# A hybrid decoder step on eight cores: the seam between the first feed-forward pass and the input projection, rearranged by thirds

## The diff under test

The squares' class is replaced by one that also holds the high and low parts of `h` and the weight stream of the projection from before the feed-forward's end. Beside the last down pass ScalarE makes the high parts of thirds 2 and 1 and twelve of the 24 squares; GpSimd adds these and splits the first weight block; VectorE makes the eight low parts of third 2 in place of additions. In `project`, unit 0 runs third by third, with the sums of thirds 2 and 1 behind the products of each; ScalarE makes the other squares and the high parts of third 0, VectorE the low parts of thirds 1 and 0 and the second weight block's low part. The last sum stands behind the first third of unit 1. Units 0 and 1 take the thirds in the order 2, 1, 0, unit 2 in the order 1, 0, 2.

```diff
-class NextNorm:
...
+class Bridge:
...
+    def __init__(self, s, slots, rstd, x, gains, ones, eps_col, sq):
+        self.h = s.sb("h", [P, KC, 2, T], F32R)
+        self.w = ProjectStream(s, slots)
+        self.end = s.at
+        self.rstd, self.x, self.gains, self.ones, self.eps_col, self.sq = rstd, x, gains, ones, eps_col, sq
+        self.squared, self.added, self.h_hi_done, self.h_ready, self.summed, self.logged, self.ready = [
+            s.sem(n) for n in ("nrm_squared", "nrm_added", "h_hi_done", "h_ready", "fac_summed", "fac_logged", "fac_ready")]
 
...
+        pool.memset(self.rstd[:, :], 0.0).then_inc(self.added, 1)
+
+    def square(self, act, at, c):
+        n = KC * at + c
+        if n >= 1:
+            act.wait_ge(self.added, n)
+        act.activation(self.sq[:, c % 2, :], self.x[:, c, third(THIRD_ORDER[at])], ACT.Square).then_inc(self.squared, 1)
+
+    def add(self, eng, at, c):
+        n = KC * at + c
+        part = third(THIRD_ORDER[at])
+        eng.wait_ge(self.squared, n + 1)
+        eng.wait_ge(self.added, n + 1)
+        eng.tensor_tensor(self.rstd[:, part], self.rstd[:, part], self.sq[:, c % 2, :], ALU.add).then_inc(self.added, 1)
+
+    def high(self, act, at, c):
+        part = third(THIRD_ORDER[at])
+        act.activation(self.h[:, c, 0, part], self.x[:, c, part], ACT.Copy, scale=self.gains[:, 1, c:c + 1]).then_inc(self.h_hi_done, 1)
+
+    def low(self, dve, at, c):
+        part = third(THIRD_ORDER[at])
+        dve.wait_ge(self.h_hi_done, KC * at + c + 1)
+        dve.scalar_tensor_tensor(self.h[:, c, 1, part], self.x[:, c, part], self.gains[:, 1, c:c + 1], self.h[:, c, 0, part].bitcast(F32),
+                                 ALU.mult, ALU.subtract).then_inc(self.h_ready, 1)
+
+    def sum(self, pe, bank, at):
+        pe.wait_ge(self.added, 1 + KC * (at + 1))
+        pe.matmul(bank[:, 0:TH], self.ones, self.rstd[:, third(THIRD_ORDER[at])], start=True, stop=True).then_inc(self.summed, 1)
+
+    def log(self, act, bank, at):
+        part = third(THIRD_ORDER[at])
+        act.wait_ge(self.summed, at + 1)
+        act.activation(self.rstd[:, part], bank[:, 0:TH], ACT.Ln, bias=self.eps_col, scale=1.0 / D).then_inc(self.logged, 1)
+
+    def root(self, act, at):
+        part = third(THIRD_ORDER[at])
+        act.wait_ge(self.logged, at + 1)
+        act.activation(self.rstd[:, part], self.rstd[:, part], ACT.Exp, scale=-0.5).then_inc(self.ready, 1)
+
+
+BRIDGE_SQUARES = 12
+
...
+def third_order(n):
+
+    return THIRD_ORDER if n < 2 else (1, 0, 2) if n == 2 else (0, 1, 2)
...
         @block.gpsimd
         def _(pool):
...
-            nrm.clear(pool)
-            for at, b in enumerate(THIRD_ORDER):
-                for c in range(0, KC, 2):
-                    nrm.add_part(pool, at, b, c)
+            bridge.clear(pool)
+            for n in range(BRIDGE_SQUARES):
+                bridge.add(pool, n // KC, n % KC)
+                if n == KC - 1:
+                    bridge.w.split_lo(pool, 0)
...
@@ -804,10 +833,15 @@
                 group(i, 1, True)
             group(0, GROUPS - 1, False)
             act.wait_ge(mid_ready, 6 * GROUPS)
-            for at, b in enumerate(THIRD_ORDER):
+            act.wait_ge(gu_done, steps_before(GROUPS - 2, 1, N_STEPS))
+            for at in range(NB - 1):
                 for c in range(KC):
                     act.wait_ge(x_final, KC * at + c + 1)
-                    nrm.square_part(act, x[:, c, third(b)], at, b, c)
+                    bridge.high(act, at, c)
+                    if KC * at + c < BRIDGE_SQUARES:
+                        bridge.square(act, at, c)
+                    if at == 0 and c == 3:
+                        bridge.w.split_hi(act, 0)
 
         @block.vector
         def _(dve):
@@ -1017,9 +1051,8 @@
                     add(0, GROUPS - 1, c, b, n).then_inc(x_final, 1)
                     dve.wait_ge(x_final, n + 1)
                     dve.sem_inc(free[n % 6], 1)
-                    if n >= 2 and n % 2:
-                        nrm.add_part(dve, (n - 2) // KC, THIRD_ORDER[(n - 2) // KC], (n - 2) % KC)
-            nrm.add_part(dve, NB - 1, THIRD_ORDER[NB - 1], KC - 1)
+                    if n >= KC and n % 2:
+                        bridge.low(dve, 0, (n - KC) // 2)
...
 
         @block.sync
         def _(sp):
-            slots.take_over(sp, w.raw_loaded)
...
         @block.gpsimd
         def _(pool):
             turns.zero_old(pool)
-            for n in range(POOL_SPLITS):
+            for n in range(BRIDGE_SQUARES, NB * KC - 2):
+                bridge.add(pool, n // KC, n % KC)
+            pool.wait_ge(w.lo_done, 2)
+            for n in range(2, POOL_SPLITS):
                 w.split_lo(pool, n)
...
@@ -1266,14 +1299,16 @@
 
             def unit(n):
                 pe.wait_ge(w.lo_done, n + 1)
-                for b in range(NB):
-                    if n:
-                        pe.wait_ge(bank_free[b], n)
+                for at, b in enumerate(third_order(n)):
+                    pe.wait_ge(bank_free[b], n)
                     for k in range(KC):
                         mm = third_product(n, b, k)
                     mm.then_inc(w.unit_done, 1)
-                    if b == 0 and 4 <= n < 4 + H:
+                    if at == 0 and 4 <= n < 4 + H:
                         head_b(n - 4)
+                    if at == 0 and n == 1:
+                        pe.wait_ge(bridge.logged, 1)
+                        bridge.sum(pe, sums[0], 2)
...
                 mm.then_inc(sq_summed, 1)
 
-            for b in range(NB):
-                fac.sum(pe, sums[b], b)
             pe.wait_ge(w.lo_done, 1)
-            for k in range(KC):
-                pe.wait_ge(h_ready, k + 1)
-                for b in range(NB):
+            for at, b in enumerate(THIRD_ORDER):
+                for k in range(KC):
+                    pe.wait_ge(bridge.h_ready, KC * at + k + 1)
                     mm = third_product(0, b, k)
-                    if k == KC - 1:
-                        mm.then_inc(w.unit_done, 1)
+                mm.then_inc(w.unit_done, 1)
+                if at < 2:
+                    bridge.sum(pe, sums[at], at)
             unit(1)
...
-            h_high(0)
-            w.split_hi(act, 0)
-            for k in range(1, 5):
-                h_high(k)
-            for b in range(NB):
-                fac.log(act, sums[b], b)
-            fac.root(act)
-            for k in range(5, KC):
-                h_high(k)
             w.split_hi(act, 1)
+            for c_at in range(KC):
+                if c_at < KC // 2:
+                    bridge.square(act, 1, KC // 2 + c_at)
+                else:
+                    bridge.square(act, 2, c_at - KC // 2)
+                bridge.high(act, 2, c_at)
+            bridge.log(act, sums[0], 0)
+            bridge.log(act, sums[1], 1)
+            bridge.root(act, 0)
+            bridge.root(act, 1)
+            for c_at in range(KC // 2, KC):
+                bridge.square(act, 2, c_at)
             w.split_hi(act, 2)
+            bridge.log(act, sums[0], 2)
+            bridge.root(act, 2)
             act.wait_ge(cons_loaded, 32)
             act.activation(na[:, :], hp[:, 1:2], ACT.Exp).then_inc(prep_act, 1)
...
@@ -1430,15 +1466,18 @@
         def _(dve):
             dve.memset(pre[:, :, 0:GP], 0.0).then_inc(pads_zero, 1)
             dve.memset(per_token[:, :, :, :], 0.0).then_inc(pads_zero, 1)
-            for k in range(KC):
-                dve.wait_ge(h_hi_done, k + 1)
-                dve.scalar_tensor_tensor(h[:, k, 1, :], x[:, k, :], gains[:, 1, k:k + 1], h[:, k, 0, :].bitcast(F32),
-                                         ALU.mult, ALU.subtract).then_inc(h_ready, 1)
-            dve.wait_ge(fac.ready, NB)
+            for at in (1, 2):
+                for c_at in range(KC):
+                    bridge.low(dve, at, c_at)
+                if at == 1:
+                    w.split_lo(dve, 1)
+            bridge.add(dve, 2, KC - 2)
+            bridge.add(dve, 2, KC - 1)
             ch = Chain(vec)
             dve.wait_ge(cons_loaded, 32)
-            for b in range(NB):
-                dve.wait_ge(w.unit_done, b + 1)
+            for at, b in enumerate(THIRD_ORDER):
+                dve.wait_ge(bridge.ready, at + 1)
+                dve.wait_ge(w.unit_done, at + 1)
                 dve.tensor_tensor(raw[0][:, third(b)], bank[b][0:2 * H, 0:TH], rstd[0:2 * H, third(b)], ALU.mult).then_inc(bank_free[b], 1)
...
-                for b in range(NB):
-                    dve.wait_ge(w.unit_done, NB * n + b + 1)
+                for at, b in enumerate(third_order(n)):
+                    dve.wait_ge(w.unit_done, NB * n + at + 1)
...
+        sq_end = Scope(nc, ctx, "gap", x_end + 4 * P * KC // 2).sb("sq_end", [P, 2, TH])
+        bridge = Bridge(Scope(nc, ctx, "brg", base), slots, rstd, x, gains, ones[:, :], eps_col, sq_end)
```

(39 more changed lines are left out.)

## What the kernel has to compute

```python
def layer(x, ...):
    x = x + 0.5 * swiglu(rmsnorm(x, n_f1), f1_g, f1_u, f1_d)
    h = rmsnorm(x, n_mix)
    proj = h @ w_in
    sc_b, sc_c, sc_x, qkv_pre, a_raw, b_raw, z, gate_a, gate_b = split_columns(proj)
    ...  # short convolution, gated DeltaNet
    x = x + merged @ w_o
    x = x + 0.5 * swiglu(rmsnorm(x, n_f2), f2_g, f2_u, f2_d)
    return x, ...

def rmsnorm(x, g):
    xf = x.astype(jnp.float32)
    y = xf * lax.rsqrt(jnp.mean(xf * xf, axis=-1, keepdims=True) + EPS)
    return (y * g.astype(jnp.float32)).astype(x.dtype)
```

## Baseline

| what | value |
|---|---|
| time, 2 runs | 1507.45 and 1640.26 us |
| the profiled execution: its own time | 1506.32 us |
| its span (slowest core; all cores 1492.9 to 1504.5) | 1504.5 us |
| TensorE (PE) busy | 1438.8 us, 96% |
| VectorE (DVE) busy | 767.9 us, 51% |
| ScalarE (ACT) busy | 477.8 us, 32% |
| GpSimd (POOL) busy | 491.2 us, 33% |
| PE busy from 759 to 763 us | 0.51 of 4.00 us |
| PE busy from 800 to 830 us | 30.00 of 30.00 us |

### One profiled run, no edit

One profiled execution on the slowest core, in us unless ns is written; L12 is line 12 of the kernel. 1 busy time (PEld: TensorE's weight loads), 2 busy tenths in 40 slices (PEclk: granted clock), 3 DMA queues, 4 the chain that ended last, 5 costly groups with the idle time before them and its releaser, 6 DMA issues. The chain is left out here.

```text
span 1504.5 us, 24519 instructions; the slowest of 8 cores (1492.9 to 1504.5 us)
## 1 busy us (share of the span) xinstructions
PE 1438.8 (96%) x9864; PEld 1404.0 (93%) x9864; DVE 767.9 (51%) x1489; ACT 477.8 (32%) x818; POOL 491.2 (33%) x450
## 2 busy tenths in 40 slices
PE   3999999999999999999989999997989999999997
PEld 3999999999999999999979899997989988989997
DVE  6764454635444453544567776764865542331211
ACT  5423222232322313232475665212232224312001
POOL 1234344353434435343543232392572322000000
PEclk9999999999999999999989999998999998999999
DMA  6001110110111011021110233547646542389980
GB/s 198 21 29 57 57 57 29 56 57 29 61 52 57 29 56 57 29 75 38 57 59 29 85 100 99 153 159 211 193 116 189 172 132 77 113 237 330 328 297 15
DMA packets 95808, 157.85 MB, mean 105 GB/s; under 512 B 25424, under 2 KB 62672, under 8 KB 95696
## 3 DMA queue, kind: packets, MB, share of 16 engines
q1 hardware_dynamic: 95696, 156.28, 33.1%
HBM read 140.67 MB, written 15.59 MB: 104 GB/s over the span
## 5 line engine op out<-in xcount | busy, mean ns | idle before, releaser
L421 POOL TENSOR_TENSOR ffn_w_lo<-g_w_raw,ffn_w_hi 128x512 fp32r<-128x512 f32 x190 | 251.3, 1336 | 312.1 <-ACT ffn_w_hi L693 311.5
L600 PE MATMUL ffn_bank<-ffn_h,ffn_w_hi 128*128 128x352 f32 x976 | 316.7, 324 | 3.5 <-DVE ffn_h L838 2.0
L602 PE MATMUL ffn_bank<-ffn_h,ffn_w_lo 128*128 128x352 f32 x976 | 316.2, 324 | 0.0
L601 PE MATMUL ffn_bank<-ffn_h,ffn_w_hi 128*128 128x352 f32 x976 | 314.7, 322 | 0.0
L600 PEld LDWEIGHTS ffn_bank<-ffn_h,ffn_w_hi 128*128 128x128 f32 x976 | 184.2, 189 | 5.0 <-DVE ffn_h L838 2.5
L602 PEld LDWEIGHTS ffn_bank<-ffn_h,ffn_w_lo 128*128 128x128 f32 x976 | 185.9, 190 | 0.0
L601 PEld LDWEIGHTS ffn_bank<-ffn_h,ffn_w_hi 128*128 128x128 f32 x976 | 184.1, 189 | 0.2 <-issue 0.2
L693 ACT ACTIVATE ffn_w_hi<-g_w_raw 128x512 fp32r<-128x512 f32 x190 | 115.1, 626 | 210.7 <-PE ffn_bank L194 78.8
L192 PE MATMUL ffn_bank<-ffn_mid_hi,ffn_w_hi 128*128 128x352 f32 x528 | 171.2, 324 | 2.6 <-POOL ffn_w_lo L421 1.7
L193 PE MATMUL ffn_bank<-ffn_mid_lo,ffn_w_hi 128*128 128x352 f32 x528 | 169.9, 322 | 0.0
L194 PE MATMUL ffn_bank<-ffn_mid_hi,ffn_w_lo 128*128 128x352 f32 x528 | 169.9, 322 | 0.0
(11 more groups left out here) (296 smaller groups left out, 2194.6 us busy)
## 6 DMA issues: line engine op xcount, KB each, us to landing
late_late_raw<-in_w_in SPq DMA_DIRECT2D x56, 512.0 KB, 4.4
g_w_raw<-in_ffn_w_gate SPq DMA_DIRECT2D x22, 512.0 KB, 4.3
g_w_raw<-in_ffn_w_down SPq DMA_DIRECT2D x22, 512.0 KB, 4.2
g_w_raw<-in_ffn_w_up SPq DMA_DIRECT2D x21, 512.0 KB, 4.1
g_w_raw<-in_w_in SPq DMA_DIRECT2D x17, 512.0 KB, 4.8
scratch_kv<-prj_out SPq DMA_DIRECT2D x16, 528.0 KB, 2.8
fin_w_ring<-in_ffn_w_gate SPq DMA_DIRECT2D x16, 512.0 KB, 19.4
fin_w_ring<-in_ffn_w_up SPq DMA_DIRECT2D x16, 512.0 KB, 19.6
```

What stands on the lines that cost most here:

```text
L421: pool.tensor_tensor(self.lo[:, k, :, :], self.source(i, g, pair, name), self.hi[:, k, :, :].bitcast(F32), ALU.subtract).then_inc(self.lo_ ...
L600: pe.matmul(bank[k][:, 0:TH], w_hi, hi, start=first and kc == 0, stop=False, skip_group_check=True)
L601: pe.matmul(bank[k][:, 0:TH], w_hi, lo, start=False, stop=False, skip_group_check=True)
L602: mm = pe.matmul(bank[k][:, 0:TH], w_lo, hi, start=False, stop=kc == KC // 2 - 1, skip_group_check=True)
```

## Measured

Slower: a run takes 0.57% more time than it did.

The kernel takes 1515.01 us (median of 11 runs) with the change and 1506.82 us (median of 10) without it, on the same chip. The ratio is 1.0057, with a 95% interval of 1.0045 to 1.007: 7 to 10.5 us slower, within the 2% that counts as the same.

What follows compares the result with a forecast made beforehand. TensorE was taken as the engine everything waits for, short of work. The first block's gain of 5 to 6 us is lost at its reads, the third block starts some 6 us later: 1513 us, range 1501 to 1521.

Steps and rivals of the forecast that it cites:

- the pace given to VectorE and GpSimd side by side: Between first block and its reads: GpSimd's additions pace eight squares and high parts until 771 us; VectorE's two additions precede its reads.
- TensorE has no slack behind the third block: Behind the third projection block: TensorE cannot make up the third block's start, forecast some 6 us later.
- First product at about 762.3 us, 6.4 earlier: Projection's start: block's end no longer waits for GpSimd's 0.93 us additions; first product at about 762.3 instead of 768.7 us.
- Eight squares and high parts, paced by GpSimd's additions, until 771: Between the first block and its reads: eight squares and high parts run at the pace of GpSimd's additions until 771.
- First block done at 775 to 776.5, 5 to 6 us earlier: First projection block: runs by thirds, low parts just ahead, and ends near 775 to 776.5 us, 5 to 6 us earlier.
- The gain lost at the reads: Between first block and reads: squares, two logarithms, two roots with 1.28 us table loads and VectorE's two additions lose the gain.
- Its bank (bank 2) free at about 780: At the first block's reads: bank 2 comes free at about 780, so TensorE idles 4 us or more there.
- Last read at 789 to 791: First block's last read: third sum behind a third of the second block, logarithm, root, two table loads; was 783.26 us.
- From there to the third block 13.8 us: From the last read's end to the third block's first product: 13.8 us as in the old chain, so start at 803 to 805.
- The loss: Third block's start: 803 to 805 us, some 6 us later, with no TensorE slack behind it.
- The other side: First block's reads: if they came as early as the block, about 6 us won, time 1501 us; no separate chance given.

## Afterwards

### Why the prediction was right in its direction, and where it missed

The forecast was a slower kernel, 1513 us, some 6 us lost; 1515.01 was measured, 8.2 us above the kernel before. The main cause is one that it named: the last of three sums stands, on TensorE, behind the first third of the second projection block. The logarithm of that sum waits 5.33 us for it, and the last read of the first projection block ends 51.41 us after GpSimd's clear of the sums instead of 43.51. The decay rates hang on that read, and the third block on the decay rates: it starts 8.39 us later. With this sum alone put back ahead of the second block, the third block came 5.9 us earlier than with the change; with the late sum alone put into the kernel before, it came 7.4 and 8.2 us later in two profiles.

The step that failed is the pace given to VectorE and GpSimd side by side, and with it the early end of the first block. Below, times without "after the clear" are on the clock of the profile before, where the clear lies at 740.05 us; times of after are medians of its eight cores, moved to that clock.

- TensorE has no slack behind the third block: the medians agree. From the third block to the end the two kernels need 700.9 and 700.8 us.
- First product at about 762.3 us, 6.4 earlier: the mechanism was right, the size was not. It came at 764.5, 4.2 earlier. TensorE began the last product of the down pass 19.15 us after the clear before and 19.26 with the change, but VectorE's last addition to `x` ended 2.1 us later. The low parts (the fp32 remainder of `h` behind its high part), which stand where VectorE had additions of squares of 0.53 us each, took 1.0 to 2.28 us while GpSimd worked and 0.58 once it rested. The old kernel's additions of squares had gone by turns between the two engines, and VectorE's kept their 0.53 us.
- Eight squares and high parts, paced by GpSimd's additions, until 771: on the profiled core ScalarE ended them at 774.0, and GpSimd's eighth addition ended at 775.9. The eight additions took 10.09 us.
- First block done at 775 to 776.5, 5 to 6 us earlier: this step failed. TensorE ended it at 780.1, 2.9 us earlier. VectorE's sixteen low parts and the weight split ahead of the reads took 14.8 us beside GpSimd's additions, and 9.2 us with those additions cut to 8 columns.
- The gain lost at the reads, through the squares, logarithms, roots and VectorE's two additions: right. The first read began 42.31 us after the clear, 0.18 later than before, though the block had ended 2.9 earlier; with the additions narrow it came only 2.1 us earlier.
- Its bank (bank 2) free at about 780: that first read, which frees it, began at 782.4, and TensorE idled 2.95 us there on the profiled core, not 4 or more.
- Last read at 789 to 791: it ended at 791.5, half a microsecond late. From the bank to that end the forecast left 9 to 11 us, and 9.1 were measured, so the overshoot came in with the late first reads. The forecast did not count the clock: on six of eight cores the third of the second block that delays the sum ran in part at a granted clock of about 0.5 and took 5.43 to 5.48 us, on the other two at 1.00 and took 3.92.
- From there to the third block 13.8 us, as in the old chain: 14.3 were measured. The transposes of the decay rates ran at a granted clock of 0.50 on the profiled core, and on all cores took 1.9 us instead of 1.2.
- The loss: by the forecast's own terms the third block would start 5.7 to 7.7 us later, and "some 6" took the low end. It stood at 805.7, above the 803 to 805 that were forecast, and the loss was 8.4 us. With GpSimd's late additions narrow it started at 803.4, inside the forecast. That the whole time came within about 2 us of 1513 is partly luck: the first block ended some 4 us later than forecast, but its reads waited for the squares and roots in any case and began 2.4 us later than forecast.
- The other side, 6 us won if the reads came early: the reads did not. Even with the third sum ahead of the second block and GpSimd's late additions narrow, the third block started 1.1 us later than before.

The Trainium skill bears on the mis-sized pace: "SBUF — State Buffer", Who interferes with whom, says that a VectorE instruction with two SBUF inputs contends with a GpSimd one that reads SBUF, and that one with at most one SBUF input, outside the two-port modes, does not. The traces agree: the low parts, both of whose inputs lie in SBUF, stretched from 0.58 to 1.0 us and more, and the additions to `x`, with one input in PSUM, took 1.18 us for two at either time.

What stays open is the last 1.1 us of the seam, 0.9 of which stand at the last read already. The share of the lower clock ahead of the third block is some 2.2 us on six of the cores, an estimate from the rows: 1.5 for the third of the second block and 0.7 for the transposes. Both stand behind waits (2.95 and 5.75 us on the profiled core), and why two cores kept the full clock behind a wait of 2.91 us is not shown.

### What to carry to other kernels

When work is taken off the start of a stage, follow the result to its last reader: here the first product came 4.2 us earlier, and one small sum placed behind a third of the next block held the last read back by some 5 to 8 us. A part that frees nothing until all of it is there (a bank, a factor, a transposed table) should have its last input issued ahead of bulk work, not behind it. Where a step on VectorE with two operands in SBUF is put beside GpSimd, take its time from rows in which GpSimd is busy.

### What the runs showed of the hardware that was not expected

- A low part of 0.58 us took 2.28 us beside a GpSimd split of 2.39 us, and 1.01 to 1.03 us beside GpSimd additions; sixteen of them and a split took 14.8 us beside full additions and 9.2 beside narrow ones. GpSimd paid too: eight additions of 352 columns took 10.09 us beside the low parts (1.26 each), where single ones in the kernel before took 0.93 to 0.96.
- ScalarE loaded the table for the logarithm ahead of the wait for its input (784.29 us, the logarithm at 790.91), so the load cost nothing there, while the load for the root, 1.28 us, stood in the chain.
- Behind 2.9 to 3.3 us of idling, TensorE's next 24 products took 5.43 to 5.48 us on six cores (a granted clock of 0.52 for the first twelve on the slowest core) and 3.92 us on two that kept the full clock. So a wait on the critical path cost those six cores some 1.5 us more than its own length.
